# Gate stage by pairs of token blocks, with comparisons on 32 rows each

### What is the reference?

```python
sc = einsum('nhcd,hckd->nhck', (xb @ w_query).reshape(nb, 8, 2, 128), sub_keys)
top_s, top_i = lax.top_k(sc, 16)                    # 8 heads, 2 halves, 128 keys each
cand_s = top_s[:, :, 0, :, None] + top_s[:, :, 1, None, :]
best_s, best_pos = lax.top_k(cand_s, 16)            # of 256 pairs of keys
idx = take_along_axis(cand_i, best_pos)             # expert = key_0 * 128 + key_1
gate = softmax(best_s)
act = gelu(einsum('nhkd,nd->nhk', expert_u[idx], xb))
out = einsum('nhk,nhkd->nd', gate * act, expert_v[idx])
```

### Which lines change?

The gate stage goes by pairs of blocks, eight tokens at a time, 32 pairs a layer. A pair has four comparisons, each on 32 rows (four tokens) at partitions 0, 32, 64 and 96 and each into a bank of its own; before, each comparison used 128 rows, of which the right operand was zero outside four tokens. The DMA that lays out the features is split in two accordingly. VectorE makes six of the eight blocks of `ohb` in one operation, and ScalarE the other two, with the gate as the scale of a Relu. `multiply` takes eight tokens in one operation. The next pair's comparisons stand in the order of TensorE after three of a pair's eight gate matmuls, behind waits for ScalarE's work on this pair.

```diff
-        bank = [... nc.psum_tensor(f"bank{i}", [P, 512], F32) ... for i in range(8)]
+        banks = ctx.enter_context(nc.psum_tensor("banks", [P, 8, 512], F32))
+        bank = [banks[:, i, :] for i in range(8)]
...
-        ohb = [raw[:, 2 + r // 2, 4 * (r % 2):4 * (r % 2) + 4, :] for r in range(4)]
+        ohb = [raw[:, 2 + r, :, :] for r in range(2)]
...
ScalarE:
-                act.dma_start(feat_rows, feat_out_t[layer].rearrange("c (s t) f k -> (t f) c s k", s=8)) \
-                    .then_inc(feat_in, 16)
+                for c in range(2):
+                    act.dma_start(feat_rows[64 * c:64 * c + 64], feat_out_t[layer][2 * c:2 * c + 2]
+                                  .rearrange("b (s t) f k -> (t f) (b s) k", t=8)).then_inc(feat_in, 16)
...
-                for n in range(64):
-                    act.wait_ge(xa_mm, 64 * layer + n + 1)
-                    if n >= 4:
-                        act.wait_ge(gate_mm, 64 * layer + n - 3)
-                    nc.scalar.activation(oha[n % 4], bank[4 + n % 2][:, :].rearrange("p (n k) -> p n k", n=4),
-                                         ACT.Relu).then_inc(oha_done, 1)
+                for m in range(32):
+                    if m >= 2:
+                        act.wait_ge(gate_mm, 32 * layer + m - 1)
+                    for q in range(2):
+                        act.wait_ge(xa_mm, 64 * layer + 2 * m + q + 1)
+                        nc.scalar.activation(oha[2 * (m % 2) + q], bank[4 + q].rearrange("p (n k) -> p n k", n=4),
+                                             ACT.Relu).then_inc(oha_done, 1)
+                    act.wait_ge(ohb_done, 32 * layer + m + 1)
+                    for t in range(6, 8):
+                        a = 8 * m + t
+                        ins = nc.scalar.activation(ohb[m % 2][:, t, :], bank[7][:, P * (t - 4):P * (t - 3)],
+                                                   ACT.Relu, scale=gate_t[:, a:a + 1])
+                    ins.then_inc(ohb_act, 1)
...
TensorE:
-                def matches(n):
-                    for c, done in ((0, xa_mm), (1, xb_mm)):
-                        nc.tensor.matmul(bank[4 + 2 * c + n % 2][:, :], feat_rows[:, 2 * c + n // 32, n % 32 // 4, :],
-                                         signs[:, 4 * (n % 4):4 * (n % 4) + 4, :], start=True,
-                                         stop=True).then_inc(done, 1)
+                def matches(m):
+                    for c in range(2):
+                        for q in range(2):
+                            u = 2 * c + q
+                            nc.tensor.matmul(bank[4 + u], feat_rows[32 * u:32 * u + 32, m, :],
+                                             signs[32 * u:32 * u + 32, 4 * u:4 * u + 4, :], start=True,
+                                             stop=True).then_inc((xa_mm, xb_mm)[c], 1)
                 matches(0)
-                matches(1)
-                for n in range(64):
-                    pe.wait_ge(oha_done, 64 * layer + n + 1)
-                    pe.wait_ge(ohb_done, 64 * layer + n + 1)
-                    if n >= 4:
-                        pe.wait_ge(gated, 64 * layer + n - 3)
-                    for t in range(4):
-                        ins = nc.tensor.matmul(bank[n % 4][:, P * t:P * (t + 1)], oha[n % 4][:, t, :].bitcast(F32),
-                                               ohb[n % 4][:, t, :], start=True, stop=True)
+                for m in range(32):
+                    pe.wait_ge(ohb_done, 32 * layer + m + 1)
+                    if m >= 2:
+                        pe.wait_ge(gated, 32 * layer + m - 1)
+                    for q in range(2):
+                        pe.wait_ge(oha_done, 64 * layer + 2 * m + q + 1)
+                        if q:
+                            pe.wait_ge(ohb_act, 32 * layer + m + 1)
+                        for t in range(4):
+                            if q == 0 and t == 3 and m < 31:
+                                pe.wait_ge(oha_done, 64 * layer + 2 * m + 2)
+                                pe.wait_ge(ohb_act, 32 * layer + m + 1)
+                                matches(m + 1)
+                            ins = nc.tensor.matmul(bank[2 * (m % 2) + q][:, P * t:P * (t + 1)],
+                                                   oha[2 * (m % 2) + q][:, t, :].bitcast(F32),
+                                                   ohb[m % 2][:, 4 * q + t, :], start=True, stop=True)
                     ins.then_inc(gate_mm, 1)
-                    if n < 62:
-                        matches(n + 2)
...
VectorE:
+                    a = 2 * (m % 2)
+                    nc.vector.tensor_tensor(v, v, banks[:, a:a + 2, :].rearrange("p a (n j) -> p j (a n)", n=4),
                                             ALU.mult).then_inc(gated, 1)
...
+                for m in range(32):
+                    dve.wait_ge(xb_mm, 64 * layer + 2 * m + 2)
+                    if m >= 2:
+                        dve.wait_ge(gate_mm, 32 * layer + m - 1)
                     nc.vector.scalar_tensor_tensor(
+                        out=ohb[m % 2][:, 0:6, :],
+                        in0=banks[:, 6:8, :].rearrange("p a (n k) -> p (a n) k", n=4)[:, 0:6, :], scalar=0.0,
+                        in1=gate_t[:, 8 * m:8 * m + 6].unsqueeze(2).to_broadcast([P, 6, P]), op0=ALU.is_gt,
                         op1=ALU.mult).then_inc(ohb_done, 1)
+                    if m:
+                        multiply(m - 1)
+                multiply(31)
```

More of the change, by code:

```diff
@@ L127, in trunk @@
         aexp = sb("aexp", [HEADS, 1])
-        bank = [ctx.enter_context(nc.psum_tensor(f"bank{i}", [P, 512], F32)) for i in range(8)]
+        banks = ctx.enter_context(nc.psum_tensor("banks", [P, 8, 512], F32))
+        bank = [banks[:, i, :] for i in range(8)]
         flat = big[:, :, :].rearrange("p a b -> p (a b)")
@@ L235, in trunk @@
         ohb_done = sem("ohb_done")
+        ohb_act = sem("ohb_act")
         xa_mm = sem("xa_mm")
@@ L309, in trunk @@
         feat_rows = small[:, :, :].rearrange("p a b -> p (a b)").bitcast(BF16) \
-            .rearrange("p (c s k) -> p c s k", c=4, s=8)
+            .rearrange("p (s k) -> p s k", s=32)
         feat_out_t = [nc.dram_tensor(f"feat{n}", [4, P, FEAT, P], BF16).ap() for n in range(2)]
@@ L364, in body @@
                             if name[0] == "v" and r == 2:
-                                sp.wait_ge(gate_mm, 64 * int(name[1]) + 64)
+                                sp.wait_ge(gate_mm, 32 * int(name[1]) + 32)
                         else:
@@ L655, in _ @@
                 act.wait_ge(feat_out, 16 * layer + 16)
-                act.dma_start(feat_rows, feat_out_t[layer].rearrange("c (s t) f k -> (t f) c s k", s=8)) \
-                    .then_inc(feat_in, 16)
+                for c in range(2):
+                    act.dma_start(feat_rows[64 * c:64 * c + 64], feat_out_t[layer][2 * c:2 * c + 2]
+                                  .rearrange("b (s t) f k -> (t f) (b s) k", t=8)).then_inc(feat_in, 16)
                 stream(f"u{layer}", gelu, 26)
-                for n in range(64):
-                    act.wait_ge(xa_mm, 64 * layer + n + 1)
-                    if n >= 4:
-                        act.wait_ge(gate_mm, 64 * layer + n - 3)
-                    nc.scalar.activation(oha[n % 4], bank[4 + n % 2][:, :].rearrange("p (n k) -> p n k", n=4),
-                                         ACT.Relu).then_inc(oha_done, 1)
+                for m in range(32):
[11 more added lines that the diff above has]
+                    ins.then_inc(ohb_act, 1)
                 def c_hi(j, r):
                     nc.scalar.activation(hhi[:, r, :], col(j), ACT.Copy).then_inc(chi, 1)
-                act.wait_ge(gated, 64 * layer + 64)
+                act.wait_ge(gated, 32 * layer + 32)
                 name = f"v{layer}"
@@ L970, in _ @@
                 pe.wait_ge(evac, EVAC[f"u{layer}"] + 128)
-                pe.wait_ge(feat_in, 16 * layer + 16)
-                def matches(n):
-                    for c, done in ((0, xa_mm), (1, xb_mm)):
-                        nc.tensor.matmul(bank[4 + 2 * c + n % 2][:, :], feat_rows[:, 2 * c + n // 32, n % 32 // 4, :],
-                                         signs[:, 4 * (n % 4):4 * (n % 4) + 4, :], start=True,
-                                         stop=True).then_inc(done, 1)
-                matches(0)
@@ L981, in _ @@
-                matches(1)
-                for n in range(64):
-                    pe.wait_ge(oha_done, 64 * layer + n + 1)
-                    pe.wait_ge(ohb_done, 64 * layer + n + 1)
-                    if n >= 4:
-                        pe.wait_ge(gated, 64 * layer + n - 3)
-                    for t in range(4):
-                        ins = nc.tensor.matmul(bank[n % 4][:, P * t:P * (t + 1)], oha[n % 4][:, t, :].bitcast(F32),
-                                               ohb[n % 4][:, t, :], start=True, stop=True)
+                pe.wait_ge(feat_in, 32 * layer + 32)
@@ L1481, in _, with multiply @@
                 dve.wait_ge(lt_v, layer + 1)
```

(17 more changed lines are left out.)

### What does the profiler show before the change?

The page is one execution under the profiler, slowest core; times in us unless marked ns, Lnnn a source line. Parts: engine busy times, 40 slices in busy tenths (PEclk is TensorE's granted clock), DMA queues, the critical chain, the costliest instruction groups (busy, mean ns, idle before and its releaser), DMA issues.

```text
span 2275.7 us, 42335 instructions
## 1 busy us (share of the span) xinstructions
PE 2154.3 (95%) x14562; PEld 1980.2 (87%) x14562; DVE 1129.8 (50%) x1857; ACT 1073.5 (47%) x1559; POOL 1264.8 (56%) x624
## 2 busy tenths in 40 slices
PE   6998899999999999999988978999999999999998
PEld 5996899999999888888878968999999988888886
DVE  5847409990002964444435651699300098444444
ACT  4643345445444444555545434544454444555453
POOL 0250668898885045555547525799888702555552
PEclk9997999999999999999999989999999999999999
DMA  4540444555563056666534313455556403565563
GB/s 147 172 133 19 149 148 157 174 167 192 187 199 106 1 176 193 193 193 194 193 119 150 110 56 130 158 167 169 182 196 200 166 1 114 192 193 193 193 193 102
DMA packets 97708, 345.66 MB, mean 152 GB/s; under 512 B 10480, under 2 KB 14064, under 8 KB 97264
## 3 DMA queue, kind: packets, MB, share of 16 engines
q1 hardware_dynamic: 94512, 340.67, 45.4%
q10 hardware_dynamic: 3136, 4.19, 0.7%
HBM read 341.68 MB, written 3.15 MB: 152 GB/s over the span
## 4 chain that ended last, share of the span: by engine, by line
PE 52%; issue 25%; POOL 21%; DVE 1%; POOLq 0%; ACT 0%; DVEq 0%; ACTq 0%
PE bank L1010 31%; POOL wlo L394 20%; PE bank L708 14%; PE bank L989 5%; PE bank L977 2%; PE bank L748 0%; DVE big L1044 0%; POOLq L398 0%; POOLq L393 0%; DVE rstd L1042 0%; DVE big L1514 0%; ACT hhi L667 0%; POOL hlo L428 0%; POOL big L412 0%; POOL big L411 0%
## 5 line engine op out<-in xcount | busy, mean ns | idle before, releaser
L394 POOL TENSOR_TENSOR wlo<-raw,whi 128x1024 fp32r<-128x1024 f32 x360 | 907.9, 2530 | 470.6 <-ACT whi L440 469.3
L708 PE MATMUL bank<-hhi,whi 128*128 128x256 f32 x3072 | 880.8, 287 | 61.1 <-DVE hlo L1054 26.4
L708 PE MATMUL bank<-hlo,whi 128*128 128x256 f32 x3072 | 876.0, 285 | 0.0
L708 PE MATMUL bank<-hhi,wlo 128*128 128x256 f32 x3072 | 875.7, 285 | 0.0
L440 ACT ACTIVATE whi<-raw 128x1024 fp32r<-128x1024 f32 x640 | 675.6, 1056 | 385.8 <-PE bank L1010 330.4
L708 PEld LDWEIGHTS bank<-hhi,whi 128*128 128x128 f32 x3072 | 597.0, 194 | 68.8 <-issue 49.9
L428 POOL TENSOR_TENSOR hlo<-big,hhi 128x256 fp32r<-128x256 f32 x256 | 352.9, 1380 | 515.5 <-ACT hhi L672 515.5
L708 PEld LDWEIGHTS bank<-hlo,whi 128*128 128x128 f32 x3072 | 596.9, 194 | 0.1
L708 PEld LDWEIGHTS bank<-hhi,wlo 128*128 128x128 f32 x3072 | 596.6, 194 | 0.0
L1510 DVE TENSOR_TENSOR wlo<-raw,whi 128x1024 fp32r<-128x1024 f32 x256 | 316.7, 1238 | 367.1 <-ACT whi L440 366.9
L1010 PE MATMUL bank<-whi,hhi 128*128 128x512 f32 x1024 | 315.4, 389 | 3.4 <-POOL hlo L428 3.4
(11 more groups left out here) (220 smaller groups left out, 1368.8 us busy)
## 6 DMA issues: line engine op xcount, KB each, us to landing
raw<-w_u SPq DMA_DIRECT2D x256, 512.0 KB, 3.4
raw<-w_v SPq DMA_DIRECT2D x256, 512.0 KB, 4.3
raw<-w_ssd_in SPq DMA_DIRECT2D x40, 512.0 KB, 3.4
raw<-w_q SPq DMA_DIRECT2D x32, 512.0 KB, 3.5
raw<-w_hgrn_in SPq DMA_DIRECT2D x32, 512.0 KB, 3.5
raw<-w_ssd_out SPq DMA_DIRECT2D x16, 512.0 KB, 3.4
raw<-w_hgrn_out SPq DMA_DIRECT2D x8, 512.0 KB, 3.5
big<-keys SPq DMA_DIRECT2D x2, 1024.0 KB, 5.5
```

What stands on the lines that cost most here:

```text
L394: nc.gpsimd.tensor_tensor(wlo[:, r, :, :], raw[:, r, :, :], whi[:, r, :, :].bitcast(F32), ALU.subtract).then_inc(lo_pool, 1)
L708: ins = nc.tensor.matmul(out, w[:, r, k, :], h[:, k, :], start=start and n == 0, stop=stop and n == 3 * KC - 1, **kw)
```

### What were the times without the change?

| what | before |
|---|---|
| time, median of 3 runs | 2275.22 us (2274.92 to 2276.9) |
| profiled execution's own time, its span | 2277.54 us, 2275.7 us |
| busy in the span: TensorE, VectorE, ScalarE, GpSimd | 95%, 50%, 47%, 56% |
| gate stage of layer 0, first comparison to last gate pass | about 723 to 809 us |
| gate stage of layer 1 | ends about 1908 us |
| 740 to 760 us: TensorE, VectorE, ScalarE busy | 20.00, 19.43, 8.96 us of 20.00 |
| granted TensorE clock, 740 to 760 us | 1.00 |

### What was predicted before the run?

Waits through VectorE's single comparison banks were taken to bound a gate-stage pair at 2.37 us, 0.28 us less than before. Over 64 pairs that gave 18 us, less some 3, so 15 us: 2260 us, range 2246 to 2277.

### Faster or slower?

Change in run time: -0.24%.

The changed kernel took 2272.19 us (median of 20 runs, 2267.27 to 2274.76) against 2277.99 us for the kernel before (20 runs, 2274.92 to 2278.97): a ratio of 0.9976, interval 0.9969 to 0.9982. It is faster by 0.24%, or 5.8 us. The forecast was 2260 us, 15 us under the 2275.22 us of the first three runs of the kernel before. The execution profiled has its own time of 2273.76 us.

What follows compares the result with a forecast made beforehand.

Steps and rivals of the forecast that it cites:

- That the comparisons would overlap: Gate stage, TensorE: four quarter-row comparisons overlap, taking little more than one, 0.22 us, instead of 0.86 us one by one.
- the forecast's way to slower: Gate stage: comparisons run one by one, VectorE starts 0.64 us later, 3.0 us a pair, 2298 us; slower had chance 0.13.
- The pair at 2.37 us: Gate stage: waits from comparisons through VectorE's operation and three gate matmuls to change-over sum to 2.37 us, against 2.65 before.
- The terms of its sum: Gate-stage pair: 0.42 us to VectorE's start, 0.98 its operation, 0.15 to gate matmuls, 0.67 three of them, about 0.15 change-over.
- The 0.15 us: Gate stage: wait from the end of VectorE's operation to the first gate matmul, taken as 0.15 us.
- the loop named for it: Gate stage: single-buffered loop from comparisons through VectorE's operation and three gate matmuls to change-over, 2.37 us a pair.
- 15 us in all: Whole kernel: 18 us gained over 64 pairs, less some 3 us, leaves 15 us, giving 2260 us.
- the 3 us set aside: Both layers' gate stages: some 3 us lost to the longer first fill and last multiply of each layer.

### Why was the prediction wrong: the pair was nearly right, the neighbours were not?

The main cause of the outcome: four 32-row comparisons overlap on TensorE, which shortens a pair (the work for eight tokens, 32 pairs a layer) from 2.65 to 2.40 us and the two gate stages by 12.5 us together; and more than half of that is lost in stages around them, of which 3.2 us to a lower TensorE clock and 1.9 us to a slower DMA issue. The whole kernel gained 5.8 us (2277.99 to 2272.19 us) where 15 were forecast.

- **That the comparisons would overlap** was right. Four lie within 0.39 us. With the same four on all 128 rows, one behind the other, a pair took 2.85 us and the kernel 2295.42 us in its one run, slower than before the change (2276.97 us beside it). That was also the forecast's way to slower, 3.0 us a pair and 2298 us, and its mechanism is thereby shown.
- **The pair at 2.37 us** was nearly right: 2.40. The terms of its sum moved both ways: VectorE starts 0.52 us behind the comparisons (0.42 taken), works 0.96 us (0.98), the first gate matmul follows after 0.05 us (0.15), and from there to the next comparisons it is 0.87 us (0.82). The 0.15 us had been read from a row whose wait was for ScalarE. And the loop named for it, from the comparisons through VectorE's operation and three gate matmuls to the next comparisons, is only one side. VectorE's two operations take 0.96 + 1.22 us and it waits 0.26 us between them for the previous pair's last gate matmuls, 2.40 us after overlaps: both loops close at the same moment. With the comparisons one gate matmul earlier the pairs took 2.31 and 2.55 us in turn, and the stage grew from 81.3 to 82.2 us. The Trainium skill ("TensorEngine Tiling (Array Packing)", "Key Properties") says that a change of tiling mode drains TensorE. By the trace the gate weight loads begin 0.23 us late behind the comparisons, which agrees. But a pair of 2.31 us, with the same 0.23 us in it, shows that at 2.40 us TensorE is not yet at its limit.
- **15 us in all** failed, and this is the step: the sum took 18 us for 64 pairs, less 3 us for the longer first fill and last multiply of each layer, and put everything outside these at nothing. The pairs gave 15.4 us (0.24 us each, not 0.28); fill and last multiply took 1.4 us. The terms left out took the rest: TensorE's clock 3.2 us in the contractions and 1.5 us in the second gate stage, the feature load 1.9 us, stretches that the change doesn't touch 3.6 us. That leaves 3.8 us, by which the two profiled executions differ; the medians differ by 5.8. That the 3 us set aside equal what the gate stages did lose beside the pairs, 1.4 + 1.5 us, is luck.
- **The clock.** The last `multiply` is 1.22 instead of 0.68 us long, TensorE sits idle 2.26 instead of 1.72 us before the contraction, and behind that its clock was granted at 1.2 instead of 2.4 GHz for a while (0.59 and 0.56 of full speed in the two stretches from 807 to 811 us). That costs 1.6 us in each layer's contraction; a like fall at the head of the second gate stage costs 1.5 us. With matmuls of zeros in the gaps the clock stayed at 1.00 and the three stretches took 348.1, 348.1 and 81.4 us instead of 349.7, 349.7 and 82.8.
- **The feature load** was in the diff and not in the sum. Split in two, it holds ScalarE for 2.25 instead of 0.82 us at its issue, in a stage where ScalarE feeds the weight split. The end of the u stage grew from 93.1 to 94.1 and 94.0 us in the two layers; issued by SyncE, with the same packets but about 16 us earlier, it was 93.1 again in both.
- **What remains open.** The stretches that the change doesn't touch took 3.6 us longer in the changed kernel's profile (630.8 and 572.7 us, against 630.0 and 569.9), and 4.2 us longer in a second one. Variants of the changed kernel took 628.4 to 629.6 and 569.3 to 569.9 us there. These stretches hold the token mixers, where TensorE waits a lot and runs in part at the lower clock. The traces show the clock at work: the same 32 or so matmuls of layer 1's mixer took 7.7 us at a granted clock of 0.56 in the changed kernel and 5.1 us at 1.00 in the kernel with zeros. Why the falls lie differently in each program was not tested. It also means that the variants' total times (2265.18 us with zeros, 2265.71 us with the load moved) are no measure of their edits; the stretches are.

### What carries over to other kernels?

Where matmuls contract over 32 rows, four of them on different rows and into different banks can overlap (here 0.32 us for four, where one on 128 rows took 0.22), but ask which waits take over once TensorE is no longer the limit. When operations are merged into larger ones, look at the last of them: what stands behind the stage waits for it, and here a gap on TensorE that grew by 0.54 us cost another 1.6 us in clock. Price every line of a diff, also a DMA that is only laid out anew: its issue stands in some engine's order.

### What did the runs show of the hardware that was not expected?

- Four matmuls on 32 different rows each, 512 columns long, take 0.32 us from their start to that of the gate passes behind them (761.08 to 761.40), against 2 x 0.43 = 0.86 us for four on 128 rows: 2.7-fold. The Trainium skill ("TensorE: Matmul & The Clock Gate", "Measured speedup vs the span model") has 3.07-fold for this packing; for this kernel, with its changes between 32 and 128 rows, the measured 2.7 decides.
- TensorE's idle time of 2.26 us ahead of the contraction was followed by the lower clock in both layers, in the changed kernel and in every variant that left this idle time as it was; 1.72 us in the kernel before was not, nor 0.53 us with the gap filled. At the head of the gate stage 1.25 us of idle time was followed by the lower clock in four of eight cases: in layer 1 of both profiles of the changed kernel, in both layers with the load on SyncE, in neither with the comparisons one gate matmul earlier. So the length of that gap alone does not decide.
- ScalarE's operation on 128 columns, with a scale per partition, took 364 ns and on 512 columns, without one, 595 ns: a quarter of the work in 0.6 of the time.
- Two DMAs of 64 partitions took 2.25 us to issue, one of 128 partitions with the same bytes 0.82 us. The pages of the profile count 9312 packets on that queue with two DMAs and 3136 with one, 4.19 MB in either case; whether the halves or their packets cost the time was not run apart.
